# Loading the weights in pairs of units, into a ring of six and eight slots

**Profiler page.** One profiled execution on the slowest core, in us unless ns is written; L12 is line 12 of the kernel. 1 busy time (PEld: TensorE's weight loads), 2 busy tenths in 40 slices (PEclk: granted clock), 3 DMA queues, 4 the chain that ended last, 5 costly groups with the idle time before them and its releaser, 6 DMA issues.

```text
span 875.2 us, 9431 instructions; the slowest of 8 cores (870.0 to 875.2 us)
## 1 busy us (share of the span) xinstructions
PE 761.1 (87%) x3281; PEld 485.2 (55%) x3281; DVE 661.6 (76%) x670; ACT 514.1 (59%) x601; POOL 266.3 (30%) x102
## 2 busy tenths in 40 slices
PE   2888999998999998899978889888888988788876
PEld 1664567886778875555544545444444554444433
DVE  4936745652664368889896899898899989899965
ACT  5526622423443234777767766766666777588764
POOL 2502443432333223222322223222332322244231
PEclk9998999999999997999999999999999999899998
DMA  8755832332211845799999999999999999999995
GB/s 253 262 122 169 268 95 73 85 96 80 79 49 49 271 138 187 269 296 305 335 330 300 316 326 325 328 327 324 324 326 327 326 330 328 324 333 327 330 312 180
DMA packets 59913, 214.90 MB, mean 246 GB/s; under 512 B 6942, under 2 KB 7070, under 8 KB 59800
## 3 DMA queue, kind: packets, MB, share of 16 engines
q1 hardware_dynamic: 57968, 210.92, 74.4%
q10 hardware_dynamic: 1898, 3.38, 1.7%
HBM read 213.14 MB, written 1.13 MB: 245 GB/s over the span
## 4 chain that ended last, share of the span: by engine, by line
PE 52%; DVE 16%; ACT 10%; issue 8%; POOL 7%; DMA 6%; SPq 1%; POOLq 0%; ACTq 0%; DVEq 0%
PE ps L417 13%; PE ps L419 12%; PE ps L418 12%; DVE wlo L368 9%; POOL wlo L368 7%; ACT whi L716 7%; PE ps L438 6%; DMA work<-w_all 4%; PE ps L440 4%; DMA work<-xT 2%; PE ps L502 1%; DVE gconv L1235 1%; PE ps L552 1%; PE ps L605 1%; PE ps L586 1%
## 5 line engine op out<-in xcount | busy, mean ns | idle before, releaser
L716 ACT ACTIVATE whi<-raw 128x1024 fp32r<-128x1024 f32 x204 | 213.5, 1056 | 167.3 <-PE ps L419 141.0
L368 POOL TENSOR_TENSOR wlo<-raw,whi 128x1024 fp32r<-128x1024 f32 x62 | 162.2, 2619 | 331.8 <-ACT whi L716 321.4
L368 DVE TENSOR_TENSOR wlo<-raw,whi 128x1024 fp32r<-128x1024 f32 x142 | 211.2, 1524 | 46.8 <-ACT whi L716 45.4
L368 DVE TENSOR_TENSOR wlo<-work,whi 128x1024 fp32r<-128x1024 f32 x154 | 212.2, 1426 | 24.9 <-ACT whi L716 24.0
L716 ACT ACTIVATE whi<-work 128x1024 fp32r<-128x1024 f32 x190 | 195.4, 1053 | 51.1 <-PE ps L419 28.0
L368 POOL TENSOR_TENSOR wlo<-work,whi 128x1024 fp32r<-128x1024 f32 x36 | 103.9, 2887 | 265.0 <-ACT whi L716 243.9
L417 PE MATMUL ps<-whi,hhi 128*128 128x512 f32 (+3 forms) x256 | 104.0, 406 | 12.4 <-DVE wlo L368 7.0
L418 PE MATMUL ps<-wlo,hhi 128*128 128x512 f32 (+3 forms) x256 | 101.3, 396 | 0.0
L419 PE MATMUL ps<-whi,hlo 128*128 128x512 f32 (+3 forms) x256 | 101.3, 396 | 0.0
L438 PE MATMUL ps<-wlo,apair 128*64 128x512 f32 x176 | 76.3, 437 | 22.7 <-POOL wlo L368 14.2
L417 PE MATMUL ps<-hhi,whi 128*128 128x512 f32 x176 | 73.3, 416 | 23.6 <-POOL wlo L368 23.6
(11 more groups left out here) (209 smaller groups left out, 949.1 us busy)
## 6 DMA issues: line engine op xcount, KB each, us to landing
raw<-w_all SPq DMA_DIRECT2D x204, 512.0 KB, 8.7
work<-w_all SPq DMA_DIRECT2D x190, 512.0 KB, 7.5
work<-xT SPq DMA_DIRECT2D x8, 512.0 KB, 13.6
work<-bias_rows ACTq DMA_DIRECT2D x16, 66.0 KB
bias_rows<-work ACTq DMA_DIRECT2D x1, 595.0 KB
x<-x_own ACTq DMA_DIRECT2D x1, 528.0 KB
cm<-cmats ACTq DMA_DIRECT2D x1, 384.0 KB, 10.0
out<-res ACTq DMA_DIRECT2D x3, 128.0 KB, 7.2
```

Source lines behind the costliest of these rows:

```text
L368: ops.tensor_tensor(wlo[:, n % NW, :], raw_slot(n), whi[:, n % NW, :].bitcast(F32), ALU.subtract).then_inc(lo_vec if lo_on_vector(n) else ...
L716: A(whi[:, n % NW, :], raw_slot(n), ACT.Copy).then_inc(hi_ready, 1)
```

**Timings so far.**

| | before |
|---|---|
| time, median of 3 runs | 878.27 us (877.99 to 878.58) |
| profiled execution, its own time | 877.03 us |
| its span on the slowest core | 875.2 us |
| TensorE, VectorE, ScalarE, GpSimd busy | 87%, 76%, 59%, 30% |
| loads of units into `raw`, into `work` | 204, 190 of 512 KB each |
| read from HBM over the span | 213.14 MB |
| shares of the chain that ended last | PE 52%, DVE 16%, ACT 10%, POOL 7%, DMA 6% |

**Reference program.**

```python
h = rmsnorm(x, norm_mix[l])
proj = h @ w_in[l]
(z, xbc, dt_raw, q, k, v, q_idx, k_idx, w_idx, sc_b, sc_c, sc_h) = jnp.split(proj, split_points, axis=-1)
y_ssd = ssd_mixer(z, xbc, dt_raw, ...)
y_att = dsa_mixer(q, k, v, q_idx, k_idx, w_idx, ...)
y_sc = sc_b * causal_dwconv(sc_c * sc_h, sc_conv_w[l])
x = x + jnp.concatenate([y_ssd, y_att, y_sc], axis=-1) @ w_out[l]
h2 = rmsnorm(x, norm_ffn[l])
g = causal_dwconv(h2 @ ffn_w_gate[l], ffn_conv_w[l])
x = x + (jax.nn.silu(g) * (h2 @ ffn_w_up[l])) @ ffn_w_down[l]
```

**Modification.** Units 2m and 2m+1 are laid side by side in HBM and loaded by one transfer of 1 MB, 8 KB contiguous for each partition. The ring has 6 slots, and 8 more from unit 58 on (before: 7, and 9 more from unit 57). Slots are handed out in pairs, a pair is loaded again once both of its low parts have been made, and one semaphore stands for a pair. All later steps work unit by unit as before.

```diff
-NRAW, NW = 7, 4
-MORE = 9
-N_MORE = FIRST["xs", 7] + 5
+NRAW, NW = 6, 4
+MORE = 8
+N_MORE = FIRST["xs", 7] + 6
...
-for _n in range(NU):
-    BEFORE.append(_n - NRAW if _n < N_MORE else -1 if _n < N_MORE + MORE else _n - NRAW - MORE)
+for _m in range(NU // 2):
+    _n = 2 * _m
+    _before = _n - NRAW if _n < N_MORE else -1 if _n < N_MORE + MORE else _n - NRAW - MORE
     _new = _n if _n < NRAW else NRAW + _n - N_MORE
-    SLOT.append(SLOT[BEFORE[_n]] if BEFORE[_n] >= 0 else _new)
-    TURN.append(TURN[BEFORE[_n]] + 1 if BEFORE[_n] >= 0 else 1)
+    for _i in range(2):
+        SLOT.append(SLOT[_before] + _i if _before >= 0 else _new + _i)
+        TURN.append(TURN[_before] + 1 if _before >= 0 else 1)
+        BEFORE.append(_before + _i if _before >= 0 else -1)
...
                 if BEFORE[n] >= 0:
 
                     wait_lo(sy, BEFORE[n])
-                sy.dma_start(raw_slot(n), w_all[n]).then_inc(raw_loaded[SLOT[n]], 16)
+                    wait_lo(sy, BEFORE[n + 1])
+                i = SLOT[n]
+                pair = raw[:, i:i + 2, :].rearrange("p s u -> p (s u)") if i < NRAW else wk(R2 + (i - NRAW) * U, 2 * U)
+                sy.dma_start(pair, w_all[n // 2]).then_inc(raw_loaded[i // 2], 16)
...
             load(0)
             for i in range(1, 4):
                 load_x(i)
-            for n in range(1, HEAD):
-                load(n)
+            load(2)
             for i in range(4, KT // 2):
                 load_x(i)
-            for n in range(HEAD, NU):
+            for n in range(4, NU, 2):
                 load(n)
...
             def high(n):
-                sc.wait_ge(raw_loaded[SLOT[n]], 16 * TURN[n])
+                sc.wait_ge(raw_loaded[SLOT[n] // 2], 16 * TURN[n])
...
+    w_all = np.ascontiguousarray(w_all.reshape(NU // 2, 2, P, U).transpose(0, 2, 1, 3).reshape(NU // 2, P, 2 * U))
```

More of the change, by code:

```diff
@@ L290, in hybrid_block @@
         xo_loaded = sem("xo_loaded")
-        raw_loaded = [sem(f"raw_loaded{i}") for i in range(NRAW + MORE)]
+        raw_loaded = [sem(f"raw_loaded{i}") for i in range((NRAW + MORE) // 2)]
         hi_ready, lo_pool, lo_vec, w_used = sem("hi_ready"), sem("lo_pool"), sem("lo_vec"), sem("w_used")
```

**After the run.** Run time went up by 0.66%.

| | before | after |
|---|---|---|
| time, median of 5 runs | 878.27 us (876.07 to 878.58) | 883.01 us (881.98 to 885.45) |
| ratio, 95% interval | | 1.0066 (1.0044 to 1.0087) |
| span of the profiled execution, slowest core | 875.2 us | 881.0 us |
| DMA packets | 59913 | 31545 |

The kernel became 0.66% slower, 5.8 us by the ratio (the two medians differ by 4.7 us). Some executions, of the kernel before too, ran slower at a lower granted clock (911.28 us, with 0.80 to 0.83 on four of the cores, in one of them); ratios and means here leave them out. The arithmetic is the same: 3281 matmuls, 670 instructions on VectorE and 601 on ScalarE stand on both pages.

The account below looks back on a forecast made before the run. Loads were taken as the limit near the end (DMA always busy 600 to 800 us, 327 GB/s), compute almost as tight. Costs of 7.4 us less a 4 us gain gave net +3.4, about 882 us, between 871 and 890.

Parts of the forecast that it names:

- two loads less ahead: Full queue, some 480 us to the end: ring of 14 units instead of 16 moves the last landing by 3.2 us.
- one more unit ahead of the last x: At the start: one more unit goes through the queue before the last x, costing another 1.6 us.
- three pairs instead of seven slots in the projections: Projections, 40 to 90 us: the first ring may cost about 1 us, mostly covered, DMA being only 55% busy.
- landing: At the end: a pair is used only when both halves have landed, costing about 1.6 us.
- the gain: 400 us of full queue: half as many packets of twice the size move an estimated 1% faster, 4 us.
- The way to a faster kernel: Rate up 3% or more, 12.7 us of weight waits gone, some 2 us lost at start: about 868 us; faster 0.30.
- the 12.7 us of waits for weights: Last 146 us before the change: ScalarE waits 6.6 + 6.1 us for weights; larger packets might remove this.

**Why the kernel became slower, and where the prediction was right.**

**The kernel became slower by two costs of similar size: the ring of 14 units instead of 16, and the later start.** With the smaller ring alone, units still loaded and freed one by one, the kernel before took 0.40% longer, 3.5 us. With the start of before given back to the changed kernel (the first 58 units loaded and freed one by one, three units ahead of the last x) the ratio was 1.0036 instead of 1.0066, 2.6 us less. Which of the two is larger is not settled: by the span averaged over the eight cores and over all executions counted, the ring taken alone cost 3.0 us, and the start 1.7 or 2.8 us, of 4.8 or 5.9 us in the two measurements of the changed kernel. Two more effects, freeing in pairs and the faster loads, nearly cancel.

**The ring.** Up to the down projection compute sets the pace, the ring is full, and each load waits for a slot. The down projection, which begins with unit 306, asks for units faster than they can be loaded: before the change its first 44 units were taken up in 62.8 us (734.9 to 797.7 us, mean of the cores), 1.43 us for each, while a load took 1.61 us at 325 GB/s. The stock in the ring carries it for a while, and then ScalarE waits for weights. With two units less in stock this begins earlier. At the start of unit 306, 8.3 units had landed that ScalarE had not begun before the change, and 6.5 with the smaller ring alone (mean of the cores). The time from there to the end, the last stage, grew from 137.7 to 140.1 us. Given back to the changed kernel (16 slots, still in pairs), the two slots took the ratio from 1.0078 to 1.0041, 3.2 us, and the last stage from 138.8 to 136.8 us. The prediction had 3.2 us for two loads less ahead: right in mechanism, and in size as far as the times tell (3.2 and 3.5 us); the last stage alone shows 2.0 to 2.4 us.

**The start.** The prediction gave 1.6 us for one more unit ahead of the last x and about 1 us for three pairs instead of seven slots in the projections, "mostly covered". The last x landed 1.64 us later on the profiled core; over four profiles with the new order and four with the old, all cores, it landed at 28.0 and 26.7 us, 1.2 us apart. Between 60 and 110 us ScalarE waited 4.2 us for weights on the profiled core, 2.7 us on the mean of the cores, and not at all before the change; without pairs there it waited 1.2 us on the mean. With only the order at the head put back, the ratio was 1.0054, too near 1.0066 to settle how the 2.6 us divide; by the averaged span the order cost 0.8 to 1.9 us and the pairs in the projections 0.8 us (standard errors of 0.6 to 1 and of 0.4 us). The prediction was right in kind, and near in size as far as these numbers tell. That the size of the first ring did it is refuted, since six slots freed one by one lost nothing by unit 306 (735.1 and 734.6 us in two kernels, before 734.9, each with a standard error of about 1 us).

3.2 and 2.6 us add up to the 5.8 us of the ratio. The two were undone in separate runs, not together, and each ratio has an interval of some 1.5 to 3 us to either side, so that they add up this exactly is chance.

**Pairs at the end.** The prediction priced landing: a pair is used only when both halves have landed, 1.6 us. No run shows that term by itself. What the runs showed is a cost that the prediction left out: a pair is loaded again only once both of its slots are free. Freed in pairs, but loaded and landed as halves of 512 KB, the last stage took 142.6 us, and with 14 slots freed one by one 140.1 us. That is 2.5 us: a freed slot waits for its neighbour, and the stock at the start of unit 306 was 5.0 units instead of 6.5.

**The step that failed is the gain.** The prediction said 1% on 400 us of full queue, 4 us. Both factors were wrong. Where the DMA engines never rest, from 780 to 840 us, the rate rose from 325 to 338 GB/s, 4%; with halves of 4 KB per partition it fell back to 327 to 332. But this counts only while loads set the pace, some 85 us: from about 780 us to the last landing at 867 us. From 400 to 735 us the rate was 324 GB/s before and 325 after, the busy share of the DMA engines fell from 0.99 to 0.94 on the profiled core (0.96 on the mean of the cores), and the distance from unit 98 to unit 306 stayed the same (335.8 and 336.0 us, mean of the cores). A busy share of 1.00 had been taken for a limit, although ScalarE did not wait for weights once between 110 us and unit 306. What the larger loads gave, landing as a pair included, was about 3 us (142.6 us of last stage with halves, 138.8 to 140.0 with whole pairs).

Freeing in pairs and the larger loads together come to nothing that the times show: with the start of before and 14 slots the ratio is 1.0036 with pairs of 1 MB from unit 58 on, and 1.0040 with single units.

**The way to a faster kernel did not come.** It wanted a rate 3% higher, and that came; the 12.7 us of waits for weights were then to vanish, and they grew to 21.5 us on the profiled core. Over the last stage, on the mean of the cores, they were 14.3 us before, 18.2 with the smaller ring alone, 22.2 after the change, and 14.5 in the changed kernel with 16 slots. So the slots explain most of the growth, and even with 16 the waits only came back to those of before. That kernel kept the late start and stayed 0.41% slower than the kernel before. No run has 16 slots, the start of before and pairs behind it together, so whether that is faster is not shown.

The Trainium skill says in "Perfetto Trace Analysis", section "DMA Optimizations", that larger DMA sizes saturate the HBM better, and names 2 KB to 4 KB or 8 KB as such a step. This trace agrees where loads set the pace (325 to 338 GB/s), and shows no gain in time where compute does (324 and 325 GB/s).

The forecast of 882 us came close to the measured 883.01 partly by luck. The costs were 8 to 9 us by the runs (3.2 to 3.5 for the slots, 2.6 at the start, 2.5 for freeing in pairs) instead of 7.4, with freeing in the place of landing. The gain was about 3 us with landing already taken off, where the prediction had 4 less 1.6: a rate four times as much better as forecast, over about a fifth of the stretch.

**What to carry to other kernels.**

A larger transfer that is paid for with slots of the ring trades rate for stock. Before making it, look at what the engine that uses the loads waits for: where it never waits for a load, rate is worth nothing, however busy the DMA engines are, and the stock decides how late the stage behind runs dry. That the loads wait for free slots is no such sign, since here they did so in both kinds of stretch (263.5 of 335 us where compute set the pace, 36.9 of 60 us where loads did). If loads are joined, these runs argue for keeping the number of bytes that the ring holds, for freeing slots one by one, and for joining only where a stage is bound by loads; no run tried all of this at once. At the head, where the first result waits for several small tiles, a joined load delays all that is behind it in the queue (the last x by 1.2 us here).

**What was not expected of the hardware.**

From 780 to 840 us, with all eight cores loading and the DMA engines busy all the time, the rate still depended on the size of the loads: 324 to 332 GB/s for a core with loads of 512 KB in 4 KB packets (the kernel before, the same with the smaller ring, and the changed kernel with halves), 335 to 341 GB/s with loads of 1 MB in 8 KB packets (the changed kernel twice, with the head of before, with pairs from unit 58 on, and with 16 slots, one pair in eight as halves). Load and packet grew together, so which of the two does it is not shown. The busy share of the DMA engines did not tell a stretch that loads limit from one that they do not: before the change it was 0.99 at 324 GB/s from 400 to 735 us, where no load was waited for, and 1.00 at 325 GB/s from 780 to 840 us, where loads were. The Trainium skill ("HBM Reference", "Specifications (TRN2)") puts the share of a core at about 358 GB/s; no run here came nearer than 341 in that stretch.
